# Block maxima as the negated exponent bias, without rounding to powers of two, in the attention stage of a hybrid layer

**Profile.** The page is one execution under the profiler, slowest core; times in us unless marked ns, Lnnn a source line. Parts: engine busy times, 40 slices in busy tenths (PEclk is TensorE's granted clock), DMA queues, the critical chain, the costliest instruction groups (busy, mean ns, idle before and its releaser), DMA issues.

```text
span 5587.0 us, 69133 instructions; the slowest of 8 cores (5557.0 to 5587.0 us)
## 1 busy us (share of the span) xinstructions
PE 3364.5 (60%) x23048; PEld 1992.9 (36%) x23048; DVE 2601.8 (47%) x4787; ACT 1386.4 (25%) x3062; POOL 670.4 (12%) x321
## 2 busy tenths in 40 slices
PE   7773113443543354345377778777752559999788
PEld 1111111221222122122255555555541336666333
DVE  0003542433334333343337777777872447777103
ACT  0002221221221122122124444444442212222001
POOL 0000000000000000000013222232220122222220
PEclk9886555665665676567589988988866779999889
DMA  7763242001000100100263333433105234444645
GB/s 246 234 214 132 99 148 85 1 3 51 1 1 12 42 1 4 50 1 1 68 223 144 131 138 131 144 137 123 63 20 195 88 120 152 152 152 131 217 159 181
DMA packets 164929, 585.97 MB, mean 105 GB/s; under 512 B 17576, under 2 KB 96056, under 8 KB 112712
## 3 DMA queue, kind: packets, MB, share of 16 engines
q1 hardware_dynamic: 141020, 488.70, 26.1%
q10 hardware_dynamic: 23564, 92.86, 5.1%
HBM read 532.70 MB, written 48.82 MB: 104 GB/s over the span
## 4 chain that ended last, share of the span: by engine, by line
PE 47%; DVE 24%; DMA 10%; issue 8%; ACT 8%; DVEq 1%; SPq 1%; ACTq 0%; POOL 0%; POOLq 0%
PE ps L1385 11%; PE ps L524 7%; PE ps L265 6%; DVE cv L668 4%; PE ps L1466 4%; DVE bint L1042 3%; PE ps L903 3%; DMA wst<-w_in 3%; PE ps L545 2%; DVE bmax L1040 2%; PE ps L908 2%; PE ps L928 2%; ACT Pb L976 2%; PE ps L1340 2%; DMA wA<-w_ada 1%
## 5 line engine op out<-in xcount | busy, mean ns | idle before, releaser
L1385 PE MATMUL ps<-h2T,wu 128*128 128x342 bf16 x4224 | 616.1, 308 | 8.6 <-POOL wu L1374 8.6
L976 ACT ACTIVATE Pb<-ps,bneg 114x256 bf16<-114x256 f32 x912 | 385.3, 473 | 549.8 <-DVE bneg L1044 429.7
L1385 PEld LDWEIGHTS ps<-h2T,wu 128*128 128x128 bf16 x4224 | 408.9, 97 | 215.6 <-issue 8.8
L524 PE MATMUL ps<-hT,wx 128*128 128x512 bf16 x1024 | 267.6, 427 | 244.8 <-DVE wzd L643 244.8
L928 PE MATMUL ps<-KT,q 128*114 128x512 bf16 (+1 forms) x544 | 237.6, 437 | 293.2 <-ACT Pb L976 247.8
L265 PE MATMUL ps<-wA,sc_silu 128*1 128x512 f32 x768 | 343.5, 610 | 106.5 <-DMA wA<-w_ada 106.5
L1040 DVE TENSOR_REDUCE bmax<-ps 114x2 f32<-114x512 f32 (+1 forms) x472 | 315.1, 668 | 106.6 <-PE ps L928 93.3
L1110 POOL CAST wk<-wst 128x2048 bf16<-128x2048 f32 x8 | 15.1, 1892 | 2879.7 <-DMA wst<-w_qkv 2772.4
L534 PE MATMUL ps<-cst,xhT 128*128 128x128 f32 x256 | 68.2, 421 | 474.8 <-ACT xhT L602 474.8
L903 PE MATMUL ps<-hTb,wk 128*128 128x512 bf16 x1024 | 306.3, 437 | 37.4 <-DMA hTb<-hTd 36.4
L1122 POOL TENSOR_TENSOR dg<-ident,wsel 114x1824 bf16<-114x1824 bf16 (+3 forms) x72 | 214.6, 2980 | 816.4 <-ACT wsel L981 695.9
(11 more groups left out here) (186 smaller groups left out, 5304.5 us busy)
## 6 DMA issues: line engine op xcount, KB each, us to landing
hTb<-hTd SPq DMA_DIRECT2D x64, 2048.0 KB, 9.2
wu<-w_up SPq DMA_DIRECT2D x88, 1024.0 KB, 5.8
wA<-w_ada SPq DMA_DIRECT2D x48, 1024.0 KB, 7.7
wA<-w_ada ACTq DMA_DIRECT2D x48, 1024.0 KB, 7.0
wd<-w_down SPq DMA_DIRECT2D x44, 1024.0 KB, 5.3
xt<-xl SPq DMA_DIRECT2D x32, 1024.0 KB, 4.8
wst<-w_in SPq DMA_DIRECT2D x24, 1024.0 KB, 5.6
wst<-w_qkv SPq DMA_DIRECT2D x24, 1024.0 KB, 6.5
```

Source lines behind the costliest of these rows:

```text
L524: mm = pe.matmul(ps[:, :], wsrc[u][:, kc, :], hTv[:, kc, tc * 512:(tc + 1) * 512], start=(kc == 0), stop=(kc == 15))
L976: act.activation(out=Pb[n % 2][0:TQ, (b + j) * 256:(b + j + 1) * 256], in_=src[0:TQ, j * 256:(j + 1) * 256], func=AF.Exp, bias=bneg[n % 3] ...
L1385: mm = pe.matmul(PS[m % 8][:, 0:342], wv[:, kc, :], h2Tv[:, kc, part * 342:(part + 1) * 342], start=(kc == 0), stop=(kc == 15))
```

**Timings so far.**

| what | before |
|---|---|
| runs, median (lowest to highest), us | 5632.31 (5585.56 to 5765.28), 3 runs |
| profiled execution, its own time, us | 5588.59 |
| its span, slowest core, us | 5587.0 |
| spans of the 8 cores, us | 5557.0 to 5587.0 |
| busy in the span: PE, DVE, ACT, POOL | 3364.5, 2601.8, 1386.4, 670.4 |
| first and last bint (L1042), us from the start | 2872.6 and 4169.6 |

**Task.**

```python
gate = einsum('bhqd,bhnd->bhqn', qc, k_mean)          # n < own block
_, sel = top_k(gate, 3)
logits = concat([q @ k[sel] * scale + bias, q @ k_own * scale + bias])
p = softmax(logits); out = p @ v
```

**Patch.** One reduction with negate writes the bias, minus the exact maximum; the two operations that rounded it are gone. The block logit is mask minus that bias, its maximum is again written negated, and it is the bias of the block exponential, so the subtraction is gone too.

```diff
-    bmax = [M.tile("bmax%d" % i, 16, F32) for i in range(3)]
-    bint = [M.tile("bint%d" % i, 16, F32) for i in range(3)]
...
-                    act.activation(out=wsel[...], in_=tsel[...], func=AF.Exp, scale=LN2)
+                    act.activation(out=wsel[...], in_=tsel[...], func=AF.Exp, bias=tmx[n % 2][0:TQ, 0:1])
...
-                dve.tensor_reduce(out=bmax[n % 3][0:TQ, bs], in_=src[...], axis=AX.X, op=ALU.max)
-                dve.wait_ge(*hv.at("mx", h, i, s))
-                dve.tensor_scalar(out=bint[n % 3][0:TQ, bs], in0=bmax[n % 3][0:TQ, bs], scalar1=1.0 / LN2, scalar2=MAGIC, op0=ALU.mult, op1=ALU.add)
-                dve.wait_ge(*hv.at("bi", h, i, s))
-                dve.tensor_scalar(out=bneg[n % 3][0:TQ, bs], in0=bint[n % 3][0:TQ, bs], scalar1=-MAGIC, scalar2=-LN2, op0=ALU.add, op1=ALU.mult)
+                dve.tensor_reduce(out=bneg[n % 3][0:TQ, bs], in_=src[...], axis=AX.X, op=ALU.max, negate=True)
                 if last:
...
-                    dve.scalar_tensor_tensor(out=tsel[...], in0=bint[...], scalar=-MAGIC, in1=seln[...], op0=ALU.add, op1=ALU.add)
+                    dve.wait_ge(*hv.at("nb", h, i, 1))
+                    dve.tensor_tensor(out=tsel[...], in0=seln[...], in1=bneg[...], op=ALU.subtract)
                     dve.wait_ge(*hv.at("ts", h, i))
-                    dve.tensor_reduce(out=tmx[...], in_=tsel[...], axis=AX.X, op=ALU.max)
-                    dve.wait_ge(*hv.at("tm", h, i))
-                    dve.tensor_scalar(out=tsel[...], in0=tsel[...], scalar1=tmx[n % 2][0:TQ, 0:1], scalar2=None, op0=ALU.subtract)
+                    dve.tensor_reduce(out=tmx[...], in_=tsel[...], axis=AX.X, op=ALU.max, negate=True)
```

More of the change, by code:

```diff
@@ L767, in build_nc @@
     LAG, LPV = 11, 2
-    LN2 = math.log(2.0)
-    MAGIC = 1.5 * 2.0 ** 23
     NB = [(Q0 + (i + 1) * TQ - 1) // 256 + 1 for i in range(NOWN)]
@@ L980, in heads_act @@
                         act.wait_ge(*hg.at("d", *tiles[n - 2]))
-                    act.activation(out=wsel[n % 2][0:TQ, 0:NB[i]], in_=tsel[n % 2][0:TQ, 0:NB[i]], func=AF.Exp, scale=LN2).then_inc(ha.sem, ha.step("w", h, i))
+                    act.activation(out=wsel[n % 2][0:TQ, 0:NB[i]], in_=tsel[n % 2][0:TQ, 0:NB[i]], func=AF.Exp, bias=tmx[n % 2][0:TQ, 0:1]).then_inc(ha.sem, ha.step("w", h, i))
             kk = k - LAG
@@ L1039, in heads_dve @@
                     src = ps
-                dve.tensor_reduce(out=bmax[n % 3][0:TQ, bs], in_=src[0:TQ, 0:nb * 256].rearrange("p (b t) -> p b t", b=nb), axis=AX.X, op=ALU.max).then_inc(hv.sem, hv.step("mx", h, i, s))
-                dve.wait_ge(*hv.at("mx", h, i, s))
-                dve.tensor_scalar(out=bint[n % 3][0:TQ, bs], in0=bmax[n % 3][0:TQ, bs], scalar1=1.0 / LN2, scalar2=MAGIC, op0=ALU.mult, op1=ALU.add).then_inc(hv.sem, hv.step("bi", h, i, s))
-                dve.wait_ge(*hv.at("bi", h, i, s))
-                dve.tensor_scalar(out=bneg[n % 3][0:TQ, bs], in0=bint[n % 3][0:TQ, bs], scalar1=-MAGIC, scalar2=-LN2, op0=ALU.add, op1=ALU.mult).then_inc(hv.sem, hv.step("nb", h, i, 1 if last else (0, s)))
+                dve.tensor_reduce(out=bneg[n % 3][0:TQ, bs], in_=src[0:TQ, 0:nb * 256].rearrange("p (b t) -> p b t", b=nb), axis=AX.X, op=ALU.max, negate=True).then_inc(hv.sem, hv.step("nb", h, i, 1 if last else (0, s)))
                 if last:
@@ L1050, in heads_dve @@
                         dve.wait_ge(*hv.at("sn", h))
-                    dve.scalar_tensor_tensor(out=tsel[n % 2][0:TQ, 0:N], in0=bint[n % 3][0:TQ, 0:N], scalar=-MAGIC, in1=seln[h % 2][0:TQ, i * 16:i * 16 + N], op0=ALU.add, op1=ALU.add).then_inc(hv.sem, hv.step("ts", h, i))
+                    dve.wait_ge(*hv.at("nb", h, i, 1))
+                    dve.tensor_tensor(out=tsel[n % 2][0:TQ, 0:N], in0=seln[h % 2][0:TQ, i * 16:i * 16 + N], in1=bneg[n % 3][0:TQ, 0:N], op=ALU.subtract).then_inc(hv.sem, hv.step("ts", h, i))
                     dve.wait_ge(*hv.at("ts", h, i))
-                    dve.tensor_reduce(out=tmx[n % 2][0:TQ, 0:1], in_=tsel[n % 2][0:TQ, 0:N], axis=AX.X, op=ALU.max).then_inc(hv.sem, hv.step("tm", h, i))
-                    dve.wait_ge(*hv.at("tm", h, i))
-                    dve.tensor_scalar(out=tsel[n % 2][0:TQ, 0:N], in0=tsel[n % 2][0:TQ, 0:N], scalar1=tmx[n % 2][0:TQ, 0:1], scalar2=None, op0=ALU.subtract).then_inc(hv.sem, hv.step("d", h, i))
+                    dve.tensor_reduce(out=tmx[n % 2][0:TQ, 0:1], in_=tsel[n % 2][0:TQ, 0:N], axis=AX.X, op=ALU.max, negate=True).then_inc(hv.sem, hv.step("d", h, i))
             kk = k - LAG
```

**Forecast.** VectorE's ring bounds the attention steps, stalled once per tile, with TensorE the next limit. 255 us in steps with projection work plus 50 in the last 160 us make 305 off 5588.6: about 5284, said as 5290 us; range 5200 to 5400.

**After the run.**

| | before | after |
|---|---|---|
| runs, median (lowest to highest), us | 5632.31 (5585.56 to 5765.28) | 5218.17 (5214.39 to 5241.58) |
| profiled execution, us | 5588.59 | 5218.17 |
| its span, slowest core, us | 5587.0 | 5216.6 |
| attention steps, first to last S matmul, us | 2870.8 to 4167.1: 1296 | 2868.5 to 3802.3: 934 |
| of these without the last head | to 4020.9: 1150 | to 3702.9: 834 |

The ratio is 0.932, 95% interval 0.920 to 0.943. The attention steps lost 362 of the 370 us of span.

What follows compares the result with a forecast made beforehand.

Steps and rivals of the forecast that it cites:

- The hold-up is of the tensor_scalar operations beside GpSimd's diagonal: Once per tile, while GpSimd writes dg, a tensor_scalar is held up (bint 2.04 us) and TensorE idles 2.65 us.
- 360 us of VectorE's busy time and 110 us of gaps go: Between 2870 and 4170 us, VectorE loses this busy time and semaphore gaps, not counted in full because TensorE limits next.
- In the steps with projection work 45 of every 55 us that can be had come back, 255 us: Over 1140 us of such steps, some 45 of 55 us per 200 us of TensorE's idle and slowed time return.
- 10 to 15 us in every 200 for work at the lower clock: In steps with projection work, value of TensorE's slowed work, with a fifth of the stretch at 1.2 GHz.
- 10 of every 55 us were to stay: In steps with projection work, the rest of the 55 us stays as waits of two steps in the ring.
- The last head's steps lose 50 us: In the last 160 us VectorE sets the pace; 68 steps each lose 0.9 us, 50 us taken.
- the forecast's upper bound of 60 us: Most the last 68 steps could lose together: 0.47 + 0.24 us and two gaps of 0.11 us each.
- The tile's end adds nearly nothing: At a tile's end the block operations are short, so changing them adds nearly nothing to the gain.
- The rival, that the stall moves to whatever VectorE does beside the diagonal: Stall moves to tile-end operations or the PT copy, TensorE idles as before: about 5650 us; within 2% had chance 0.06.
- A slower negated reduction: Part of the no-gain case: the reduction with negate is slightly slower, giving about 5650 us with the stall moved.
- the allowance for a median above the profiled run: Whole program: 5290 us said instead of about 5284, since the median before lay above the profiled run.

**Why the prediction was right, and which term was too small.**

The main cause of the gain, from 5587.0 to 5216.6 us of span: before the change VectorE made the exponent's bias by two operations on two numbers, and once per tile GpSimd's writing of the diagonal block weights (2.98 us in the mean, 72 times) held them up. TensorE, whose next logits wait for that exponential, stopped with them. With GpSimd's writing cut to one block and VectorE's code untouched, the attention steps fell from 1296 to 1080 us. With the two operations replaced by two small reductions in the same place of the chain, which GpSimd does not hold up (153 to 159 ns each), they fell to 1044 us, up to about 25 us of that, by estimate, through a shorter tile end and shorter small operations. Taking these two away altogether, as the change does, gave the other 110 us, down to 934 us. With one tensor_scalar put back alone, its mean was 409 ns and the kernel took 5393 to 5397 us.

- *The hold-up is of the tensor_scalar operations beside GpSimd's diagonal.* Right in its cause and too narrow in its form. It was read from a reduction beside the diagonal that still took 0.68 us; that was weak evidence, as this reduction began 0.14 us before the diagonal. After the change two reductions that began behind the start of a diagonal took 0.69 and 0.68 us. With GpSimd's diagonal cut to one block the same two operations went from 473 and 243 ns to 217 and 201 ns, and the kernel to about 5360 us. But with the same arithmetic in a form with two tensors from SBUF as inputs the means stayed at 465 and 233 ns and the time did not move (ratio 1.003). A small reduction passes: of the two at each of 544 steps none took more than 159 ns. The Trainium skill, page "SBUF — State Buffer", section "Who interferes with whom", orders them in this way: a tensor_scalar that uses both ports, and an instruction with two SBUF inputs beside a GpSimd instruction that reads SBUF, wait for the pair of ports shared with GpSimd, and a tensor_reduce never does on trn2. All three agree with these runs. Which ports were used no trace here shows; the durations do.
- *360 us of VectorE's busy time and 110 us of gaps go, but don't count in full, as TensorE is the next limit.* Right. 470 us left VectorE, and the stage lost 362 us. After the change TensorE is busy 95% of the steps with projection work, and VectorE waits 170 us for logits.
- *In the steps with projection work 45 of every 55 us that can be had come back, 255 us.* Too small: 316 us, from 1150 to 834 us. The term that was mis-sized is what TensorE's own busy time would give back. I had 10 to 15 us in every 200 for work at the lower clock; the busy time fell from 910 to 793 us for the same matmuls, which is 117 / 1150 x 200 = 20 us. Of this 89 us, 15 in every 200, went with the hold-up while the granted clock rose from 0.90 to 0.99: that is the slowed work, at the top of what I gave it. The other 28 us went when the two small reductions left the chain, at an unchanged clock, and the sum had no term for them. Idle time fell by 199 us, where 10 of every 55 us were to stay: 41 us stayed, somewhat less than the 57 us that this comes to. The slowed work could have been sized from the trace of before: in the 2.6 us of a stop the granted clock was still 0.99, and in the 3.4 us of work behind it 0.51, so the fifth of the time at 1.2 GHz is time with TensorE busy, and costs up to half of itself, 20 us in every 200 by this estimate.
- *The last head's steps lose 50 us.* Right: 146 to 99 us, 47 us. There is no projection work there and VectorE set the pace: its busy time fell by 49 us, from 123 to 75, and the stage with it. The 15 us of gaps that the forecast's upper bound of 60 us counted did not come on top.
- *The tile's end adds nearly nothing.* Right: with its subtraction put back alone the stage was 9 us longer and the kernel took 5230 to 5236 us.
- *The rival, that the stall moves to whatever VectorE does beside the diagonal.* It did not: two of the reductions of 512 numbers ran beside one diagonal in 0.69 and 0.68 us, and the copies out of PSUM have a mean of 623 ns against 630 before. A slower negated reduction did not come either: 689 against 685 ns, and 686 ns with negate where two small reductions follow it.

The median came to 5218 us where 5290 was said. Of the 72 us, 61 are the steps with projection work (some 43 TensorE's busy time, 17 its idle time), 6 the allowance for a median above the profiled run, which was not needed (5214 to 5242 us), and 7 lie in the rest of the program, less 3 in the last head's steps.

**What to carry to other kernels.**

A mean far above the median of a tiny VectorE operation (473 against 170 ns) is a hold-up and not a cost: look at what GpSimd runs at that moment, and put the operation in a form that passes beside it (here a reduction, with the sign folded in), before shortening anything. Price a stop of TensorE with the work behind it: here 2.65 us of waiting were followed by 3.4 us at half clock, and 50 of 63 such stops had a lowered clock behind them. And when the stall is gone, ask what is next: here two small reductions put in behind the bias, where nobody waits for them, still made the attention steps 62 us longer, by two operations of 155 ns and two gaps of 107 ns at each of 544 steps.

**What the runs showed of the hardware that was not expected.**

- A scalar_tensor_tensor on 2 numbers per partition, both inputs in SBUF, was held up as a tensor_scalar is: 3.15 us beside a diagonal of 3.23 us.
- A conversion by GpSimd (128x2048 to bf16, 1.89 us) holds up a tensor_scalar on 2 numbers per partition as the diagonal does: 1.82 us, begun 0.09 us behind it.
- The block exponential on 114x13 to 114x16 takes 290 to 308 ns with a bias read from SBUF, and 214 to 218 ns without one.
- One tensor_scalar is left beside GpSimd's work, at the gate of each head: 8 times, shortest 0.68 us, median 2.75 us, longest 2.91 us, for 9 numbers per partition. At the last one TensorE waited 5.02 us for the exponential behind it, and its next matmul of 512 columns took 0.65 us.
